# First expert pair's gate and up products ahead of the loop, without merges of zeros, and a loop body that ends with the next body's

### What does this kernel compute?

```python
def hier_moe(x, rg, rg_b, re, re_b, wg, wu, wd):
    ...
    out = jnp.zeros(t.shape, jnp.float32)
    for e in range(N_EXPERTS):
        h = jax.nn.silu(t @ wg[e]) * (t @ wu[e])
        out = out + combine[:, e:e + 1] * (h @ wd[e]).astype(jnp.float32)
    return out.astype(x.dtype).reshape(B, S, D)
```

### Which lines change?

TensorE's and VectorE's code for a pair is cut into a stage that ends with the hidden values (`hidden_stage`, `hidden_weighted`) and one with the down products (`output_stage`, `output_rests`). The first pair's hidden stage stands ahead of the loop and has no merge; a body begins with the output stage of its first pair and ends, if it isn't the last, with the hidden stage of the next body's first pair. In the first pair of a body, the first gate part of the second pair is taken in two halves of its chunks, in front of and behind the turns of the hidden values, so ahead of the first pair's down products. Its product goes to bank 0, so one of the merges of that pair goes to bank 1 in place of bank 0. GpSimd no longer writes zeros to `yhi` and `ylo`. The waits' counts go down by one pair's merges.

```diff
+        def merged_in(j, i):
+
+            return 1 if (j, i) == (0, 2) else MERGED_IN[i]
+
...
-            pool.memset(moe_r[:, moe_at[0] - 2 * D:moe_at[0]].bitcast(F32), 0.0).then_inc(m_ylo, 2)
...
-            def expert_part_product(body, j, part):
+            def expert_part_product(body, j, part, chunks=range(FC)):
...
-                for k in range(FC):
+                for k in chunks:
...
-                done.then_inc(PART_USED[part], 1)
+                if FC - 1 in chunks:
+                    done.then_inc(PART_USED[part], 1)
...
+            def hidden_stage(body, j, merges):
...
+                if merges:
+                    pe.wait_ge(m_acc, it * 4 - 2)
+                for part in range(1 if j == 1 else 0, 4):
...
+                    expert_part_product(body, j, part)
+
+                pe.wait_ge(m_cTo, it + 1)
+                if j == 0:
+                    pe.wait_ge(m_silu, it + 1)
+                    expert_part_product(body, 1, 0, (0, 1))
+                if merges:
+                    pe.wait_ge(m_ylo, it * 2 - 1)
+                    merge(j, 0)
+                pe.wait_ge(m_h, it + 1)
+                hexp_rows = hexp[:, :].rearrange("p (j q i) -> p j i q", i=2, q=P)
+                for f in range(FC):
+                    done = pe.transpose(bank[:, 4, f * P:(f + 1) * P], hexp_rows[:, f // 2, f % 2, :],
+                                        ident[:, :])
+                done.then_inc(m_hT, 1)
+                if j == 0:
+                    expert_part_product(body, 1, 0, (2, 3))
+                else:
+                    pe.wait_ge(m_silu, it + 1)
+                if merges:
+                    pe.wait_ge(m_ylo, it * 2)
+                    merge(j, 1)
...
+                pe.wait_ge(m_hTo, it + 1)
+                down(0, 0)
+                down(1, 0).then_inc(m_d0, 1)
+                down(0, 1).then_inc(m_y0, 1)
+                if j % 2 and not (last and j == BODY - 1):
+                    next_group()
+                down(1, 1).then_inc(m_y, 1)
+
             def pairs_of_body(body, last):
 
                 for j in range(BODY):
...
                     if j:
...
+                        hidden_stage(body, j, True)
+                    output_stage(body, j, last)
                 if not last:
-                    pe.wait_ge(m_acc, (body + 1) * (4 * BODY) + 2)
-                    expert_part_product(body + 1, 0, 0)
-
+                    hidden_stage(body + 1, 0, True)
+
+            hidden_stage(0, 0, False)
             pe.wait_ge(s_np, 2)
```

More of the change, by code:

```diff
@@ L1408, in gather, with merge @@
                 last.then_inc(m_xg, 1)
-            def merge(before, half):
+            def merge(j, half):
                 for t in range(TB):
                     for part in (yhi, ylo):
-                        last = pe.matmul(bank[:, MERGED_IN[2 * half + t], :], comb[:, before % 2, t * P:(t + 1) * P],
+                        last = pe.matmul(bank[:, merged_in(j, 2 * half + t), :], comb[:, (j + 1) % 2, t * P:(t + 1) * P],
                                          part[:, half * HALF:(half + 1) * HALF], start=(part is yhi),
@@ L1450, in expert_part_product @@
                                          start=(h == 0 and k == 0), stop=(h == 1 and k == FC - 1))
-                done.then_inc(PART_USED[part], 1)
+                if FC - 1 in chunks:
+                    done.then_inc(PART_USED[part], 1)
             gather_first()
-            expert_part_product(0, 0, 0)
-            pe.wait_ge(s_np, 1)
-            npass = pe.value_load(npass_i[0:1, 0:1], min_val=1, max_val=PASSES)
+            def hidden_stage(body, j, merges):
+                it = body * BODY + j
+                group = body * (BODY // 2) + j // 2
+                own = disp[:, :, 2 * (j % 2):2 * (j % 2) + 2, :].bitcast(F32)
+                if merges:
+                    pe.wait_ge(m_acc, it * 4 - 2)
+                for part in range(1 if j == 1 else 0, 4):
+                    if part == 2:
+                        if j % 2 == 0:
+                            pe.wait_ge(m_xga, group * 4 + 2)
+                            pe.wait_ge(s_h1lo, TB)
+                            gather(2)
+                            pe.wait_ge(m_xgd, group * 4 + 2)
+                            gather(3)
+                        pe.wait_ge(m_wcur, it * 2 + 2)
+                        for t in range(TB):
+                            pe.transpose(bank[:, 7, t * P:(t + 1) * P], own[:, t].rearrange("p e s -> p (e s)"),
+                                         ident[:, :])
+                        for t in range(TB):
+                            done = pe.matmul(bank[:, 7, TB * P:TB * P + 4],
+                                             disp[:, t, 2 * (j % 2):2 * (j % 2) + 2, :].rearrange("p e s -> p (e s)"),
+                                             wcur[:, t].rearrange("p i e -> p (i e)"),
+                                             start=(t == 0), stop=(t == TB - 1))
+                        done.then_inc(m_cT, 1)
+                    expert_part_product(body, j, part)
[10 more added lines that the diff above has]
+                    done = pe.transpose(bank[:, 4, f * P:(f + 1) * P], hexp_rows[:, f // 2, f % 2, :],
+                                        ident[:, :])
+                done.then_inc(m_hT, 1)
[6 more added lines that the diff above has]
+                    merge(j, 1)
@@ new lines, in output_stage, with down, next_group @@
+            def output_stage(body, j, last):
+                it = body * BODY + j
+                group = body * (BODY // 2) + j // 2
+                def down(half, part):
+                    w = slot_weights(body, 6 * j + 4 + part)
+                    for f in (2 * part, 2 * part + 1):
+                        for e in range(2):
+                            done = pe.matmul(bank[CAP * e:CAP * e + CAP, 5 + half, :],
+                                             hexT[:, f * P + CAP * e:f * P + CAP * e + CAP],
+                                             w[e][:, f % 2 * D + half * HALF:f % 2 * D + (half + 1) * HALF],
+                                             start=(f == 0), stop=(f == FC - 1))
+                    return done
+                def next_group():
+                    pe.wait_ge(m_disp, (group + 2) * TB)
+                    pe.wait_ge(m_acc, it * 4)
+                    gather(0)
+                    gather(1)
+                pe.wait_ge(m_hTo, it + 1)
[5 more added lines that the diff above has]
+                down(1, 1).then_inc(m_y, 1)
@@ L1457, in pairs_of_body @@
             def pairs_of_body(body, last):
                 for j in range(BODY):
-                    it = body * BODY + j
-                    group = body * (BODY // 2) + j // 2
-                    own = disp[:, :, 2 * (j % 2):2 * (j % 2) + 2, :].bitcast(F32)
                     if j:
[L1465 to L1524, removed]
@@ L1525, in pairs_of_body @@
-                    down(1, 1).then_inc(m_y, 1)
+                        hidden_stage(body, j, True)
+                    output_stage(body, j, last)
                 if not last:
-                    pe.wait_ge(m_acc, (body + 1) * (4 * BODY) + 2)
-                    expert_part_product(body + 1, 0, 0)
+                    hidden_stage(body + 1, 0, True)
+            hidden_stage(0, 0, False)
             pe.wait_ge(s_np, 2)
@@ L1535, in _ @@
             pairs_of_body(last_body, True)
[L1537 to L1540, removed]
+            pe.wait_ge(m_acc, last_body * (4 * BODY) + 4 * BODY - 2)
+            pe.wait_ge(m_ylo, last_body * (2 * BODY) + 2 * BODY - 1)
+            merge(BODY, 0)
             pe.wait_ge(m_yf, 1)
@@ L2051, in gathered, with merged @@
                         .then_inc(m_xgd, 1)
-            def merged(i):
+            def merged(j, i):
                 half, t = divmod(i, 2)
                 o = acc[:, t, half * HALF:(half + 1) * HALF]
-                return dve.tensor_tensor(o, o, bank[:, MERGED_IN[i], :], ALU.add)
+                return dve.tensor_tensor(o, o, bank[:, merged_in(j, i), :], ALU.add)
             def summed(i):
@@ L2064, in summed, with hidden_weighted @@
                                               op1=ALU.add, accum_out=stats[:, t, half, 0:1]))
+            def hidden_weighted(body, j, merges, final=False):
+                it = body * BODY + j
+                group = body * (BODY // 2) + j // 2
+                if j % 2 == 0:
+                    dve.wait_ge(m_xg, group * 4 + 4)
+                    gathered(3)
+                dve.wait_ge(m_cT, it + 1)
+                dve.tensor_copy(comb[:, j % 2, :], bank[:, 7, 0:TB * P])
+                for e in range(2):
+                    r = slice(CAP * e, CAP * e + CAP)
+                    done = dve.tensor_reduce(wslot[r, :], bank[r, 7, TB * P + e:TB * P + e + 3:2], AX.X, ALU.add)
+                done.then_inc(m_cTo, 1)
+                if j % 2 and not final:
+                    dispatch(group + 1)
+                dve.wait_ge(m_cTo, it + 1)
```

(64 more changed lines are left out.)

### What does the profiler show before the change?

One profiled execution on the slowest core, in us unless ns is written; L12 is line 12 of the kernel. 1 busy time (PEld: TensorE's weight loads), 2 busy tenths in 40 slices (PEclk: granted clock), 3 DMA queues, 4 the chain that ended last, 5 costly groups with the idle time before them and its releaser, 6 DMA issues.

```text
span 454.9 us, 6980 instructions
## 1 busy us (share of the span) xinstructions
PE 439.4 (97%) x2785; PEld 303.3 (67%) x2785; DVE 256.6 (56%) x523; ACT 171.1 (38%) x272; POOL 63.7 (14%) x73
## 2 busy tenths in 40 slices
PE   7999999999999999999999999999999999999891
PEld 6889999999999999998864435443444434443240
DVE  5178979989987778996683414131421313231067
ACT  4168575446575679172672101111111101111022
POOL 8983930000000000000115300000000000000000
PEclk9999999999999999999999999999999999999996
DMA  7994543533555543999989999999999999999942
GB/s 242 287 335 156 187 158 135 180 124 148 184 186 186 187 146 136 405 419 378 423 329 398 407 421 421 423 418 424 420 420 424 420 420 420 419 424 419 421 170 92
DMA packets 38993, 139.96 MB, mean 308 GB/s; under 512 B 6768, under 2 KB 11017, under 8 KB 26672
## 3 DMA queue, kind: packets, MB, share of 16 engines
q1 hardware_dynamic: 37568, 137.67, 77.3%
q10 hardware_dynamic: 752, 1.58, 1.0%
q0 software_dynamic: 640, 0.26, 0.4%
HBM read 138.45 MB, written 1.05 MB: 307 GB/s over the span
## 4 chain that ended last, share of the span: by engine, by line
PE 76%; DMA 8%; SPq 7%; DVE 5%; ACT 3%; issue 1%; DVEq 0%
PE bank L1448 18%; PE bank L1195 18%; PE bank L1506 10%; PE bank L1102 6%; DMA ring<-in_expert_w_down_dram 6%; PE bank L1329 5%; SPq L495 4%; PE bank L1414 3%; PE bank L1404 3%; PE bank L1318 3%; DMA ring<-in_w_in_dram 2%; SPq L510 2%; PE bank L1073 2%; PE bank L1115 1%; PE bank L1127 1%; ACT rounded L895 1%
## 5 line engine op out<-in xcount | busy, mean ns | idle before, releaser
L1448 PE MATMUL bank<-ring,gates 128*64 128x512 f32 x496 | 113.2, 594 | 2.1 <-DMA ring<-in_expert_w_up_dram 1.3
L1195 PE MATMUL bank<-rounded 128*128 128x256 f32 x768 | 95.0, 284 | 0.0
L1195 PEld LDWEIGHTS bank<-rounded 128*128 128x128 f32 x768 | 92.8, 192 | 0.8 <-issue 0.7
L1448 PEld LDWEIGHTS bank<-ring,gates 128*64 128x64 f32 x496 | 36.2, 137 | 66.9 <-issue 63.3
L1506 PE MATMUL bank<-ring,gates 128*64 128x512 f32 x240 | 57.6, 597 | 0.1
L1657 DVE TENSOR_TENSOR rounded<-ring,rounded 128x1024 fp32r<-128x1024 f32 x32 | 37.0, 1218 | 8.3 <-ACT rounded L776 8.3
L1506 PEld LDWEIGHTS bank<-ring,gates 128*64 128x64 f32 x240 | 17.2, 137 | 34.0 <-issue 30.4
L2090 DVE SCALAR_TENSOR_TENSOR gates<-gates,bank 128x512 f32<-128x512 f32 x8 | 6.0, 747 | 48.7 <-PE bank L1448 48.7
L776 ACT ACTIVATE rounded<-ring 128x1024 fp32r<-128x1024 f32 x32 | 31.2, 1056 | 4.5 <-PE bank L1102 4.5
L2110 DVE TENSOR_TENSOR rounded<-bank,rounded 128x512 fp32r<-128x512 f32 x14 | 9.7, 691 | 39.8 <-ACT rounded L999 31.1
L1102 PE MATMUL bank<-rounded 128*128 128x256 f32 x240 | 29.6, 284 | 0.0
(11 more groups left out here) (302 smaller groups left out, 593.7 us busy)
## 6 DMA issues: line engine op xcount, KB each, us to landing
ring<-in_expert_w_up_dram SPq DMA_DIRECT2D x32, 1024.0 KB, 16.3
ring<-in_expert_w_gate_dram SPq DMA_DIRECT2D x30, 1024.0 KB, 15.4
ring<-in_expert_w_down_dram SPq DMA_DIRECT2D x30, 1024.0 KB, 16.8
ring<-in_w_in_dram SPq DMA_DIRECT2D x10, 2048.0 KB, 7.8
ring<-in_w_branch_dram SPq DMA_DIRECT2D x2, 2048.0 KB, 8.1
ring<-in_w_out_dram SPq DMA_DIRECT2D x2, 2048.0 KB, 10.4
ring<-in_w_in_dram SPq DMA_DIRECT2D x3, 1024.0 KB, 13.3
work<-in_expert_w_gate_dram SPq DMA_DIRECT2D x2, 1024.0 KB, 15.2
```

What stands on the lines that cost most here:

```text
L1195: last = pe.matmul(bank[:, b, c * T:(c + 1) * T], w[wpart][:, k, at:at + P], hT_part[hpart][:, k, :], start=(k == 0 and hpart == wpart), s ...
L1448: done = pe.matmul(bank[CAP * e:CAP * e + CAP, part % 2, :], xg[:, FC * h + k, c:c + CAP], w[e][:, k * HALF:(k + 1) * HALF], start=(h == 0 ...
```

### How long did it take before?

| what | value |
|---|---|
| time, median of 3 runs | 456.92 us (456.51 to 456.98) |
| the profiled execution: its time, its span | 456.59 us, 454.9 us |
| TensorE matmul busy | 439.4 us (97%) |
| VectorE busy | 256.6 us (56%) |
| ScalarE busy | 171.1 us (38%) |
| HBM read and written | 138.45 MB, 1.05 MB |
| gate and up products of the experts (L1448), ring slots | 496 matmuls, 113.2 us |
| down products (L1506), ring slots | 240 matmuls, 57.6 us |

### What happened to the run time?

About level: a run takes 0.25% more time than it did.

The changed kernel takes 457.85 us (median of 20 runs, 457.05 to 459.28), the kernel before 456.89 us on the same chip (20 runs, 455.96 to 457.63). The ratio is 1.0025, 95% interval 1.0016 to 1.0034: slower by 0.96 us between the medians.

The account below looks back on a forecast made before the run. Weight transfers were taken to set the end, so the 2.08 us saved on TensorE gain nothing; a loss of some 0.4 us from the late release gives 457.3 us, no change, 8 times in 10 within 456.2 to 458.3.

Parts of the forecast that it names:

- a slower kernel: Whole kernel: the outcome slower than before, given a chance of 0.30, beside 0.54 for the same and 0.16 for faster.
- the two merges of zeros: First pair's merges on TensorE, 1.15 and 0.93 us: removing them saves 2.08 us but brings no gain in time.
- puts off the down products by 1.4 us: First pair's down products, which release the next weight slots, come about 1.4 us later behind the early gate product.
- a gap in the weight stream: Next half starts at about 259.1 us, queued ones last to about 259: a gap of nothing to 1 us.
- the dip at 248 to 250 us: Weight stream nearly dries, 299 GB/s; four 1 MB halves behind it last 10 us, to about 259 us.
- the strongest way to a slower kernel: The dip in the weight stream has no margin at all, the full 1.4 us stays lost: 458.3 us.
- the second place: Second body's delayed down products: the queue is deep later, so this delay should be covered.
- A faster kernel, with TensorE setting the end: End of kernel: TensorE sets it after all, 456.9 less 2.1 is 454.8 us; chance of faster 0.16.

### Why was the prediction right in kind and what it mis-sized?

The main cause of the loss: in the first body the second pair's gate product stands in front of the first pair's down products. These count up 1.5 us later, so the transfer that waits for their weight slot is issued 1.5 us later (its release, at 257.83 in place of 256.34 us), at a place where the weight stream is thin, and the last weight, which sets the end of the kernel, lands later. The delay alone shows that this costs time: the old kernel, with 12 idle transposes (1.47 us) in front of those down products and nothing else changed, took 457.68 us beside 456.77, nearly as much over it as the change costs (457.85 beside 456.89). Taking the delay out again shows it from the other side: with half of the early product moved behind the down products that free the slots, the changed kernel took 456.77 us beside 456.77.

Point by point:

- The forecast was 457.3 us, no change, within 456.2 to 458.3. Measured were 457.85 us and a ratio of 1.0025 (1.0016 to 1.0034): inside the range, 0.55 us above the forecast. The loss is small but clear of noise, where the forecast said no change; a slower kernel had a chance of 0.30.
- It said that the two merges of zeros, 2.08 us, buy nothing because the transfers set the end. The outcome held: with neither product early and the merges gone, the kernel took 456.94 us beside 456.91. The reason is only part of it. In that kernel TensorE stood 1.01 and 0.77 us for the hidden values where the merges had been, and its down products began at 252.33 us in place of 252.39, so TensorE gained nothing there. With the product early in the first body only, TensorE did come 2.06 us sooner to the same products of the second body (344.96 and 347.02 us), and there the last weights still set the end.
- It said that the early product puts off the down products by 1.4 us and that this may open a gap in the weight stream. That held, with 1.5 us.
- It sized the gap at 0 to 1 us, some 0.4 in the sum, because four halves of 1 MB behind the dip at 248 to 250 us should last to 259 us and leave 1.3 us to spare. That is the step that was mis-sized. With the release 1.15 us later (257.49 us), within that margin, the delay alone already took the rate at 258 to 260 us from 385 to 316 GB/s; and the old kernel itself ran at 385 and 406 GB/s at 258 to 262 us, below its 421. The estimate rested on the rate at 248 to 250 us and not on that of 258 to 262. In place of 0.4 us the medians rose by 0.96 us with the whole change, 1.04 with the gate product early in the first body alone and 0.91 with the delay alone.
- It gave that case, no margin at all and 1.4 us lost, as the strongest way to a slower kernel, at 458.3 us. The medians lost two thirds of that, 0.96 us.
- It said that the second place, in the second body, is covered because the queue is deep. For the release that held: with the product early in the second body only, the kernel took 456.68 us beside 456.91. What it left out is the fixed order of the transfers: there TensorE asked for gate weights whose turn had not come. In the profiled execution of the changed kernel it stood 3.93 us at 352 us, its granted clock fell to 0.50, and the eight products and four merges behind cost about 2.5 us more than at full clock (3.68 less 1.87, and 1.81 less 1.15). In that execution, of 459.27 us, TensorE and not the transfers set the end, but only by some 0.6 us (an estimate: the last weight at 440.5 us and 3.65 us for the products that need it give 444.2, and the down products ended at 444.76). The median doesn't pay for it: with the stand filled by idle transposes the changed kernel still took 457.74 us beside 456.91. Whether it explains the two other executions above 459 us, with mean clocks of 0.985, was not tried; an execution of the kernel before took 459.89 us at a mean clock of 0.990, so the clock is not the only thing that makes a long one.
- A faster kernel, with TensorE setting the end, was given a chance of 0.16. The kernel with the merges gone and neither product early (ratio 1.0000, 0.9983 to 1.0017) shows no such gain.

How the late release gets to the end, 180 us on, is shown in part. For the one traced execution of each kernel, the table has the release, the mean rate over 436 to 440 us, in which the last weights come, and the landing of the last one.

| kernel | release, us | GB/s, 436 to 440 us | last weight, us |
|---|---|---|---|
| before | 256.34 | 88 | 438.39 |
| product early in the second body only | 256.16 | 64 | 438.35 |
| half of the product behind the first down products | 256.41 | 72 | 438.38 |
| the delay alone | 257.49 | 70 | 439.78 |
| product early in the first body only | 257.72 | 168 | 439.76 |
| the whole change | 257.83 | 137 | 440.5 |
| the whole change, stand filled | 257.96 | 109 | 438.79 |
| neither product early (clock fell) | 258.04 | 92 | 438.99 |

With the release on time the last weight landed within 0.04 us of the kernel before; with a late one it was late each time, but by 0.4 to 2.1 us and not in proportion. Part of that is bytes: with the product early in the first body only, (168 - 88) x 4 us = 0.32 MB more were left at 436 us, 0.8 us at 421 GB/s. With the delay alone there were no more bytes left than before, and the last weight was late all the same. The Trainium skill, "DMA: Bandwidth & Descriptors", section "Why a DMA increments its semaphore by 16 and not by 1", says that a transfer's engines finish independently and that only the full count means all has landed; a small rest that comes late, while the stream as a whole does not, agrees with it. That one or a few of the 16 engines were late there is argued from this, not shown, and why they were late stays open.

The same page, section "Where 436 GB/s comes from", puts the ceiling of the path into on-chip memory at 435.2 GB/s. The 421 GB/s of 400 to 420 us is 97% of it, which agrees with a stream that has little room to catch up.

### What carries over to other kernels?

When transfers set the end, what counts about a product is when it frees its buffer, and most of all where the transfer queue is thinnest. Look for that place in narrow windows of the transfer rate, and where the rate is already below the full one, plan with no margin. Here work that filled a wait cost time in front of the product that releases the next buffers, and none behind it. And a product taken ahead of its turn must find its data ahead of its turn too: with a fixed transfer order its weights come no sooner, however full the stream runs.

### What did the runs show of the hardware?

A stand of 3.93 us sent TensorE's granted clock from 1.00 to 0.50, and the next eight products of one kind took 3.68 us in place of 1.94; with 28 idle transposes in the same wait it stayed at 1.00. Shorter stands went either way. Two stands of 1.01 and 0.77 us, with the turns between them, were followed by a clock of 0.73 and 0.50 in one kernel (32 down products in 8.78 us), and by 1.00 in another with the same code up to there (7.09 us for the same 32).

The place of the loss and that of its price lie 180 us apart: a release 1.2 to 1.7 us late at 257.5 to 258 us went with a last weight 0.4 to 2.1 us late at 439 to 440 us, while the windows in between hardly tell the kernels apart (420 to 422 GB/s at 400 to 420 us in all of them).
